# Queue orders of a hybrid recurrence block: from fixed offsets to a modelled occupation of each engine

**Profiler page.** The page is one execution under the profiler, slowest core; times in us unless marked ns, Lnnn a source line. Parts: engine busy times, 40 slices in busy tenths (PEclk is TensorE's granted clock), DMA queues, the critical chain, the costliest instruction groups (busy, mean ns, idle before and its releaser), DMA issues.

```text
span 2294.4 us, 38371 instructions; the slowest of 8 cores (2280.9 to 2294.4 us)
## 1 busy us (share of the span) xinstructions
PE 2113.9 (92%) x11476; PEld 1116.1 (49%) x11476; DVE 1032.2 (45%) x1756; ACT 972.0 (42%) x1459; POOL 564.8 (25%) x671
## 2 busy tenths in 40 slices
PE   6659887898899999999999999999999999999998
PEld 2324443454455544554455455545555455545556
DVE  3634453236443662366235733473247424742323
ACT  3742662246533563256325631563246333642021
POOL 4111011000021414142414241424142313311500
PEclk9869999899899999999999999999999999999999
DMA  9999579776756465656665566557655655556576
GB/s 192 210 197 210 154 165 194 175 208 157 215 164 178 143 183 175 179 145 168 192 179 147 164 196 177 148 149 205 174 161 144 210 164 166 149 172 169 176 202 209
DMA packets 232790, 405.27 MB, mean 177 GB/s; under 512 B 24208, under 2 KB 66704, under 8 KB 232592
## 3 DMA queue, kind: packets, MB, share of 16 engines
q1 hardware_dynamic: 210080, 364.55, 53.9%
q0 software_dynamic: 20880, 36.32, 11.2%
q10 hardware_dynamic: 1632, 1.94, 0.3%
HBM read 385.94 MB, written 53.08 MB: 191 GB/s over the span
## 4 chain that ended last, share of the span: by engine, by line
PE 72%; DVE 7%; issue 7%; DMA 7%; ACT 4%; POOL 2%; SPq 0%; DVEq 0%; ACTq 0%; POOLq 0%
PE psa L812 63%; PE psa L831 3%; PE psa L832 3%; DMA wsc<-wr 3%; DMA wr<-wpk 2%; DMA fa<-xT 2%; DVE fa L1257 1%; DVE fa L1148 1%; PE psa L854 1%; DVE fa L1176 1%; DVE ba L1169 1%; POOL fa L1352 1%; DVE ba L1238 1%; PE psa L871 1%; PE psa L873 1%
## 5 line engine op out<-in xcount | busy, mean ns | idle before, releaser
L812 PE MATMUL psa<-ba,wr 128*128 128x452 bf16 (+3 forms) x8556 | 1681.3, 355 | 18.2 <-DVE ba L1231 9.8
L812 PEld LDWEIGHTS psa<-ba,wr 128*128 128x128 bf16 x8556 | 835.8, 99 | 779.2 <-issue 61.3
L1245 DVE TENSOR_TENSOR ba<-psa,fa 128x452 bf16<-128x452 f32 (+1 forms) x198 | 124.8, 630 | 336.6 <-PE psa L812 300.8
L1352 POOL TENSOR_TENSOR fa<-fa 128x452 f32<-128x452 f32 x160 | 154.9, 968 | 390.8 <-DVE fa L1250 198.8
L1047 ACT ACTIVATE fa<-psa 128x452 f32<-128x452 f32 (+1 forms) x198 | 108.2, 550 | 284.9 <-PE psa L812 284.4
L1198 DVE SCALAR_TENSOR_TENSOR fa<-fa,psa 128x452 f32<-128x452 f32 (+1 forms) x144 | 90.4, 628 | 289.6 <-PE psa L812 277.3
L1042 ACT ACTIVATE fa<-psa 128x452 f32<-128x452 f32 (+1 forms) x144 | 79.0, 550 | 306.2 <-PE psa L812 306.2
L1176 DVE SCALAR_TENSOR_TENSOR fa<-fa,psa 128x128 f32<-128x128 f32 x288 | 99.1, 344 | 82.7 <-PE psa L863 64.3
L1137 POOL TENSOR_TENSOR fa<-fa 128x452 bf16<-128x452 f32 x48 | 56.3, 1174 | 304.9 <-DVE fa L1198 304.9
L1102 POOL TENSOR_TENSOR ba<-fa 128x452 bf16<-128x452 f32 x48 | 59.4, 1238 | 265.8 <-ACT fa L988 179.5
L812 PE MATMUL psa<-fa,wr 128*128 128x452 bf16 (+1 forms) x576 | 117.2, 359 | 3.1 <-DVE fa L1137 3.1
(11 more groups left out here) (91 smaller groups left out, 1880.9 us busy)
## 6 DMA issues: line engine op xcount, KB each, us to landing
wr<-wsc SPq DMA_DIRECT2D x1040, 256.0 KB, 2.8
wr<-wpk POOLq DMA_DIRECT2D x79, 256.0 KB, 15.6
wsc<-wr SPq DMA_DIRECT2D x79, 256.0 KB, 8.5
fa<-xT SPq DMA_DIRECT2D x8, 1808.0 KB, 9.8
wr<-wsc SPq DMA_DIRECT2D x72, 192.0 KB, 2.5
outT<-fa SPq DMA_DIRECT2D x7, 1808.0 KB, 9.4
fa<-wpk POOLq DMA_DIRECT2D x49, 256.0 KB, 8.7
wsc<-fa SPq DMA_DIRECT2D x49, 256.0 KB, 6.9
```

The source lines that it names most:

```text
L812: last = e.matmul(out[:, 0:b - a], lhsT=w.ap(k * 128, (k + 1) * 128), rhs=s.ap(a, b), start=start and k == 0, stop=stop and k == len(src) - 1)
L1245: e.tensor_tensor(out=ACT[i].ap(lo, n), in0=ps[BANK["FU", t, i]][:, 0:n - lo], in1=SG[i % 2].ap(lo, n), op=ALU.mult).then_inc(ac_ok, 1)
L1352: e.tensor_tensor(out=(SQB if p else SQA).ap(0, n - lo), in0=x[kc].ap(lo, n), in1=x[kc].ap(lo, n), op=ALU.mult).then_inc(ps_ok[k], 1)
```

**Starting point.**

- median of 3: 2304.62 us (lowest 2299.37)
- the profiled execution's own time: 2296.05 us
- its span, slowest core: 2294.4 us (cores 2280.9 to 2294.4)
- TensorE busy: 2113.9 us, 92%
- VectorE, ScalarE, GpSimd busy: 1032.2, 972.0, 564.8 us
- chain that ended last: PE 72%, DVE 7%, issue 7%, DMA 7%, ACT 4%, POOL 2%
- granted TensorE clock, mean of the core: 0.969

**Computes.**

```python
# x (8, 4096, 1024), 16 meta tokens in front; 8 heads of 128; D_FF = 2816
u = rmsnorm(h, norm_mix_g)
q_pre, f_pre, i_pre, og_pre, xp, ga, gb = split(u @ w_in)
o = hgrn2_mixer(q_pre, f_pre, i_pre, lb)     # S_t = diag(f_t) S_{t-1} + (1-f_t) i_t^T ; o_t = S_t^T q_t
ya = (rmsnorm_per_head(o, hg_norm_g) * sigmoid(og_pre)) @ w_br_hgrn
yb = pool_mixer(xp, w_pool_grp, pool_scale) @ w_br_pool   # trailing means over 2, 4, 8, 16 frames
h = h + (sigmoid(ga) * ya + sigmoid(gb) * yb) @ w_out
u = rmsnorm(h, norm_ffn_g)
h = h + (silu(u @ w_gate) * (u @ w_up)) @ w_down
out = rmsnorm(h, final_norm_g)               # meta tokens dropped
```

**Patch.** The fixed offsets go. A new table, `planned`, gives for every step of ScalarE, VectorE and GpSimd its engine, its duration, how long it can wait after it is ready (slack), its activation table and what it needs. `Plan` plays the three engines beside TensorE: an engine takes, among the steps that are ready, the one whose ready time plus slack is earliest, and the queues are sorted by the start times that come out. When TensorE's list is made, `chain` places a head's link only when its inputs have been there for MARGIN (0.8 us) in the model, and puts dense steps of the waiting work in front until then. OP of the tile before is no longer at fixed places between the first links but heads the list of that work. The number of instructions and what each of them computes stay as they are. Cut to its core:

```diff
+MARGIN = 0.8
+LOAD_US = 2.3
...
+def planned(kind, t, i):
+    if kind == "th":
+        free = [("dp", t, i - 3)] if i >= 3 else [("dp", t - 1, 6)] if t and i == 0 else all_of("mx", t - 1) if t and i == 1 else \
+            [("OP", t - 1, 7)] if t else all_of("pl", 0, 4) + all_of("hl", 0, 4) if i == 1 else []
+        return "a", 0.55, 2.0, "t", [("F", t, i)] + free
+    if kind == "qs":
+        return "a", 0.55, 3.0, "t", [("Q", t, i), ("th", t, i)]
+    if kind == "thg":
+        return "a", 0.55, 3.5, "t", [("OG", t, i)] + back("osb", t, i, 3)
+    if kind == "ln":
+        return "a", 0.77, 1.0, "e", [("th", t, i)]
+    if kind == "en":
+        return "a", 0.67, 0.0, "e", [("scan", t, i)]
+    if kind == "eb":
+        return "a", 0.58, 0.0, "e", [("en", t, i)]
+    if kind == "sq":
+        return "a", 0.55, 0.5, "", [("O", t, i)] + back("PN", t, i, 2)
+    if kind == "rl":
+        return "a", 0.55, 2.0, "e", [("PN", t, i)] + back("go", t, i, 2)
+    if kind == "rs":
+        return "a", 0.58, 2.0, "e", [("rl", t, i)]
...
+    if kind == "sl":
+        return "a", 0.55, 2.5, "t", [("FG", t, i)] + back("ac", t, i, 2, NFC)
+    if kind in ("lN1", "lN2", "lN3"):
+        g = 8 if norm_groups(kind[1:], t) > 1 else 1
+        prev = {"N1": "u", "N2": "u2", "N3": "fin"}[kind[1:]]
+        return "a", 0.55, 1.0, "e", [(kind[1:], t, g * i + k) for k in range(g)] + (all_of(prev, t - 1) if t and i == 0 else [])
...
+    if kind == "scan":
+        return "v", 1.1, 0.0, "", [("ln", t, i)]
+    if kind == "kb":
+        return "v", 1.2, 0.5, "", [("en", t, i), ("th", t, i)]
+    if kind == "qq":
+        return ("v", 0.65, 0.5, "", [("qs", t, i), ("eb", t, i)]) if t < POOL_FROM else ("p", 1.15, 1.0, "", [("qs", t, i), ("eb", t, i)])
+    if kind == "mk":
+        return "v", 1.17, 0.0, "", [("KA", t, i)]
+    if kind == "ch":
+        return "v", 0.4, 0.0, "", [("P", t, i // 5)] + back("ch", t, i, 1, 40)
+    if kind == "osb":
+        return "v", 0.63, 0.5, "", [("thg", t, i), ("sq", t, i)] + back("go", t, i, 2)
...
+    if kind == "go":
+        return "v", 0.7, 4.0, "", [("rs", t, i), ("osb", t, i)] + ([("BH", t - 1, 7)] if t else [])
...
+    if kind == "res":
+        return "v", 0.63, 2.5, "", [("OP", t, i)]
...
+    if kind == "u":
+        return "v", 0.69, 6.0, "", [("rN1", t, 0)] + ([("GA", t - 1, 7)] if t else [])
+    if kind == "u2":
+        return "v", 0.69, 7.0, "", [("rN2", t, 0)] + ([("FU", t - 1, NFC - 1)] if t else [])
+    if kind == "ac":
+        return "v", 0.63, 2.5, "", [("sl", t, i), ("FU", t, i)] + (all_of("D", t - 1, 24) if t and i == 0 else back("ac", t, i, 1, NFC))
+    if kind == "dd":
+        return "v", 0.62, 2.5, "", [("D", t, 3 * i + 2)]
+    if kind == "fin":
+        return "v", 0.69, 4.0 if t == LAST else 25.0, "", [("rN3", t, i // 8)]
+    k = kind[1:]
+    chunk = 4 * (i // 7) + (0, 1, 0, 2, 0, 3, 0)[i % 7]
+    there = [("X", t, 0)] if k == "N1" else [("res", t, chunk)] if k == "N2" else [("dd", t, chunk)]
+    return "p", 1.0 if i % 7 in (0, 1, 3, 5) else 1.15, 5.0, "", there + (back(kind, t, i, 1, 14) if i else [])
 class Plan:
+    LAT = 0.2
...
+    def expect(self, kind, t, i, more=()):
+        key = (kind, t, i)
+        eng, dur, slack, table, before = planned(kind, t, i)
+        before = [x for x in list(before) + list(more) if x not in self.done]
+        self.info[key] = (eng, dur, slack, table)
+        self.missing[key] = [set(before), self.now if not before else 0.0]
+        for x in before:
+            self.follow.setdefault(x, []).append(key)
+        if not before:
+            self.ready[eng].append((self.now, key))
+    def finish(self, key, end):
+        self.done[key] = end
+        own = self.info[key][0] if key in self.info else None
+        for f in self.follow.pop(key, ()):
+            m = self.missing[f]
+            m[0].discard(key)
+            m[1] = max(m[1], end + (0.05 if own == self.info[f][0] else self.LAT + 0.1))
+            if not m[0]:
+                self.ready[self.info[f][0]].append((m[1], f))
+    def pick(self, eng, limit):
+        now = self.free[eng]
+        if not self.ready[eng]:
+            return None
+        now = max(now, min(r for r, _ in self.ready[eng]))
+        while now <= limit:
+            best = None
+            for r, key in self.ready[eng]:
+                if r <= now:
+                    _, _, slack, table = self.info[key]
+                    due, cost = r + slack, 0.0
+                    if table and table != self.table and eng == "a":
+                        if due - 1.5 + (2.5 if self.hold else 0.0) > now:
+                            continue
+                        cost = 1.3
+                    if best is None or (due + cost, key) < best[0]:
+                        best = ((due + cost, key), r, key, cost)
+            if best:
+                return now, best
+            now = now + 0.1
+        return None
+    def run(self, limit):
+        while True:
+            first = None
+            for eng in "avp":
+                p = self.pick(eng, limit)
+                if p and p[0] <= limit and (first is None or p[0] < first[0]):
+                    first = (p[0], eng, p[1])
+            if first is None:
+                return
+            now, eng, (_, r, key, cost) = first
+            _, dur, _, table = self.info[key]
+            self.ready[eng].remove((r, key))
+            if eng == "a" and table:
+                self.table = table
+                self.hold = key[0] == "ln" or (self.hold and key[0] != "eb")
+            self.start[key] = now
+            self.free[eng] = now + dur + cost + 0.05
+            self.finish(key, now + dur + cost)
+    def inputs(self, kind, t, i, banks=True):
+        if kind in ("XP", "F", "Q", "OG", "GB", "GA"):
+            need = all_of("u", t)
+        elif kind == "V":
+            need = all_of("u", t)
+        elif kind == "GP":
+            need = all_of("pl", t, 4)
+        elif kind == "KA":
+            need = [("kb", t, i), ("qq", t, i)] + back("osb", t, i, 1)
         elif kind == "P":
...
+            need = [("mk", t, i)] + [("vc", t, 4 * (i // 4) + k) for k in range(4)]
         elif kind == "O":
...
+            need = [("ch", t, 5 * i + 3)]
         elif kind == "PN":
...
+            need = [("sq", t, i)] + back("rl", t, i, 1)
+        elif kind == "BP":
+            need = all_of("yc", t, 4)
         elif kind == "BH":
...
+            need = all_of("go", t)
+        elif kind == "OP":
+            need = all_of("mx", t)
+        elif kind in ("FG", "FU"):
+            need = all_of("u2", t)
+        elif kind == "D":
+            need = all_of("ac", t, (8, 16, NFC)[i % 3])
+        elif norm_groups(kind, t) > 1:
+            need = [("q" + kind, t, i)]
+        else:
+            need = [("s" + kind, t, 13)]
+        need = list(need)
+        if not banks:
+            return need
+        if kind in DENSE and not (kind == "D" and i % 3):
+            n = 4 if self.mm_left else NDENSE
+            for k in range(len(groups_in_banks(kind, t, i))):
+                b = self.held.get((self.at + k) % n)
+                if b:
+                    need.append(reader(*b))
+        elif (kind, t) in NORM_MM and i == 0 and 4 in self.held:
+            need.append(reader(*self.held[4]))
...
+        return need
+    def when(self, step, margin, banks=True):
+        need = self.inputs(*step, banks)
+        if any(x not in self.done for x in need):
+            return None
+        return max([self.done[x] for x in need] + [0.0]) + self.LAT + (margin if need else 0.0)
+    def ready_by_now(self, step, margin):
+        self.run(self.now)
+        w = self.when(step, margin, step[0] not in DENSE)
+        return w is not None and w <= self.now
+    def place(self, kind, t, i, margin=0.0):
+        step = (kind, t, i)
+        limit = self.now
+        self.run(limit)
+        while self.when(step, margin) is None:
+            limit += 0.5
+            assert limit < self.now + 200, (step, [x for x in self.inputs(*step) if x not in self.done])
+            self.run(limit)
+        begin = max(self.now, self.when(step, margin))
...
+        self.now = end = begin + pe_time(kind, t, i)
+        self.units = [end if x is None else x for x in self.units]
+        self.start[step] = begin
+        self.steps.append(step)
+        self.claim(kind, t, i)
+        self.finish(step, end)
...
+    def norms_due(self):
+        for t in range(NH, NT):
+            if ("X", t, 0) not in self.done and ("fin", t - NH, 7) in self.done:
+                self.finish(("X", t, 0), self.done["fin", t - NH, 7] + 32.0)
+        while self.pending and self.ready_by_now(self.pending[0], MARGIN):
+            self.place(*self.pending.pop(0))
     def put(self, kind, t, i):
...
+        self.norms_due()
+        self.place(kind, t, i)
...
+        work = outp + down[6:] + up
         def fill(k):
             for _ in range(k):
```

(273 more changed lines are left out.)

164 lines of the change are left out of this document (55 added, 109 removed).

**Effect.** The kernel now needs 4.0% less time.

The kernel became faster: it took 2207.21 and 2209.88 us against 2298.57 to 2304.62 us before, a ratio of 0.9599 with a 95% interval of 0.9564 to 0.9634, or 92 us.

What follows compares the result with a forecast made beforehand. TensorE was taken to bound the kernel, 2113.9 of 2294.4 us busy. Taking 30 us off O waits and 14 off early idle time, with 2 given back, made 42 off 2304.6: 2262 us, range 2225 to 2303.

Steps and rivals of the forecast that it cites:

- The side: Whole kernel: it would get faster; chances 0.44 faster by over 2%, 0.49 within 2%, 0.07 slower by over 2%.
- the term for the steady tiles: From 500 to 2200 us: O waits at their steady rate make 46 us, of which 30 us would go.
- which wait would go: On TensorE: the largest single wait is O's for the scaled states from VectorE, 73.3 us in 32 waits.
- the reason named for the O waits: On VectorE: four final-norm scalings, 2.48 us, which nothing on TensorE waits for, were queued ahead of a head's mask.
- the early part: From 140 to 500 us: of 55 us idle only 14 counted as gain, since DMA engines are full up to 250.
- new waits: On TensorE: new collisions (GpSimd's windows, bank reuse) would give 2 us of the gain back.
- The other side: In 8 tiles: dense steps run out, GP and the merge stand uncovered about 5 us each, leaving 2304 us.

**Why the prediction was wrong.**

The forecast was 2262 us with a range of 2225 to 2303; the measured ratio of 0.9599 stands for 2209 us, below the range. The side was right, but the forecast gain of 42 us is less than half of the measured 92. The step that failed is the term for the steady tiles, 30 us where 71 were measured.

**The main cause of the outcome** is the order of the queues of VectorE, ScalarE and GpSimd as a whole. With TensorE's old order of projections and links and only the newly modelled queues the kernel took 2210.5 us against 2290.5 (0.9632); with TensorE's new list and the queues still sorted by fixed offsets it took 2258.8 (0.9845); with both the ratio is 0.9599. The two parts overlap: the list is worth 1.5 points by itself and 0.3, within the noise, on top of the new queues. New queues bring with them other places for the norm sums in TensorE's list and for the stores and the loads of x in SyncE's queue; these were not run apart, nor were VectorE's and GpSimd's queues. With ScalarE's queue back on its old offsets the kernel took 2220.8 us (0.9708), so that queue carries a small part.

Within the queues, along TensorE's new list, three orders can be compared: fixed offsets 2258.8 us, a model that knows when each engine is occupied but not what is urgent 2239.0 us (0.9773), and the same model with the slacks 2208.5 us (0.9599). The slacks, which say how long a step may wait, are worth the larger step, 30 us. That engines run their queues strictly in order, as the Trainium skill says of ScalarE, VectorE and GpSimd in "PSUM — Partial Sum Buffer", section "Engine vs sequencer instructions", agrees with what the traces show: where a step of GpSimd waited 19.8 us for its input, GpSimd ran nothing else meanwhile.

**Right: which wait would go.** TensorE was the bound, and the largest wait was that of the link O for VectorE's scaled states. It fell from 73.3 us in 32 waits to 9.8 us in 7, and in 750 to 2000 from 33.0 us to nothing.

**Wrong: the term for the steady tiles.** The sum took 30 us from 500 us on, a part of the O waits alone. From the first KA of tile 2 (491 us before, 476 after) to the end the gain was 71 us. Of these, 55 lie between the first KA of tile 3 (743 and 722) and that of tile 8 (1926 and 1850), where the period of a tile fell from 236.5 to 225.5 us. TensorE in these five tiles, before and after:

```profile
743.09:1925.65 1182.56, 1140.24 (x6252) 603.80 (x6251) 550.77 (x891) 522.04 (x780) 377.31 (x381) 0.99 0.59 170
722.12:1849.70 1127.58, 1123.91 (x6251) 602.63 (x6250) 544.21 (x891) 585.05 (x830) 380.94 (x381) 1.00 0.64 179
```

First, idle time gave 38.6 of the 55 us (42.3 to 3.7): nearly all of it went, not two thirds of one wait. Short waits for the output scaling (KA, 4.3 us in 11 waits over 750 to 2000) and for norm sums (5.6 us in 5) went with O's. Second, the clock gave 10.3 us: behind each O wait of 4.13 us the granted clock fell from the upper to the lower of its two levels (2.4 and 1.2 GHz) for a time, with a mean of 0.70 to 0.85 over the next 10 us, and this cost 1.5 to 3.0 us in each tile; the changed kernel has no dip there. Third, some 6 us that are left are busy time as well. They may be waits hidden in busy time; this is an estimate and not shown one by one. A matmul of 452 columns takes 0.35 us but the next starts 0.19 us after it (64 of them took 12.38 us), so in the profile a stall under 0.16 us is not idle time, and a longer one shows 0.16 us too short. The Trainium skill gives N/2.4 + 2.5 ns for the isolated gap from one matmul to the next ("TensorE: Matmul & The Clock Gate", section "Back-to-back issue gap"), which makes an estimate of 190.8 ns for 452 columns, and the trace agrees: (12.38 - 0.35)/63 is 0.191 us. The same section gives about 131 ns at 512 columns for a stream of weight loads and matmuls; here such a stream took 0.216 us for each at 512 columns, and the measurement decides.

Over the whole span the core went from 2294.4 to 2208.3 us, 86.1 less: 47.8 from idle time and 38.3 from busy time, for the same 11476 matmuls. Its mean granted clock rose from 0.969 to 0.978; as full-speed time missing that is 71 us of 2294.4 and 49 us of 2208.3. The forecast counted only idle time.

**Open in part: the reason named for the O waits.** The forecast named one reason, four final-norm scalings queued ahead of a mask. Of O's 33.0 us in 750 to 2000, 20.6 are one wait of 4.13 us in each of five tiles, at the head whose mask stood behind four such scalings. The other four stood a little later, still ahead of the scaled states. All eight took about 4.8 us of VectorE there (an estimate: 2.40 us for the first four and 0.6 for each of the others, by the starts of the steps behind them), more than the wait. With the scalings moved behind the mask in the kernel before, but four of them still ahead of the scaled states, this wait was 3.26 us. So the four ahead of the mask are worth 0.87 us of it; no run took all eight away, and what they cost together stays open. Another 11.4 us are six waits of about 1.9 us, one in a tile, at a head where no final-norm scaling stood in the way. The kernel with the scalings moved was 2.3% slower as a whole, because the later store delayed the load of x and with it GpSimd's sums: TensorE waited 30.2 us for them instead of 5.6. In the changed kernel, scalings taken as soon as they are ready took 2218.6 us (0.9666 against 0.9599, with overlapping intervals), and P, not O, waited.

**Right in its number by luck: the early part.** 14 us were counted up to 500 us, out of 55 us of idle time there, since the DMA engines were full up to 250. The gain at the first KA of tile 2 was 15 us (none at that of tile 1, 245 and 246 us). But it did not come out of idle time, which was 105 us up to that point in both kernels: O's waits fell from 29.2 to 9.8 us there and the waits for the norm's squares rose from 31.4 to 48.9. TensorE's busy time fell, from 385.7 to 371.5 us for 1893 and 1894 matmuls, at a mean granted clock of 0.91 and 0.92.

**Too small: new waits.** 2 us were put down. The waits for the squares rose by 17.5 us up to the first KA of tile 2, one of 21.9 us among them. **The other side did not happen:** the dense steps did not run out; TensorE was idle for 0.2 to 1.7 us in each of the five stretches of 250 us from 750 on.

**What to carry to other kernels.**

When queues are ordered by hand, take the total of the idle time in the steady stage as what a better order can win, not the longest wait alone: here 45.0 us in 1250 became 3.8. Then add the clock's dips, which idle time does not show: here another 10.3 us. Do not count on this in every stage: the early idle time stayed at 105 us, and only the waits in it changed. Place the steps of all engines in one model, with occupation and above all with urgency: moving one group alone pushed a store, a load and another engine's queue behind it. A rule that fills a gap until an input is ready won 1.5 points while the queues were poor, and hardly anything once they were good.

**What the runs showed of the hardware that was not expected.**

ScalarE got busier while the kernel got faster: 1527 instructions instead of 1459 and 1054.4 us busy instead of 972.0, all 68 of the extra ones table loads of 1.283 us (87 us). So the number of instructions did change, in the table loads alone. One moment of the changed kernel (start, us, line):

```profile
1026.53 0.54 ACT L1181 ACTIVATE fa<-psa 128x452 f32<-128x452 f32 x1
1027.09 1.28 ACT L1146 ACT_TABLE_LOAD   x1
1028.38 0.55 ACT L1146 ACTIVATE fa<-psa 128x452 f32<-128x452 f32 x1
1028.95 1.28 ACT L1181 ACT_TABLE_LOAD   x1
1030.24 0.55 ACT L1181 ACTIVATE fa<-psa 128x452 f32<-128x452 f32 x1
1030.81 1.28 ACT L1149 ACT_TABLE_LOAD   x1
```

Three switches within 5.0 us, each about 1.3 us from the end of one activation to the start of the next, and TensorE was idle for only 0.2 us between 1026 and 1032. With the new queues on TensorE's old order there were only 12 more loads (1471 instructions), at 0.9632, and with ScalarE's queue back on its offsets none (1459), at 0.9708; so the extra loads come where the model orders ScalarE along the new list, and are not what made the kernel fast. The Trainium skill puts a switch at about 2.66 us, 1283 ns of load and 1380 ns of drain ("ScalarE: Activation LUTs", section "What ACT_TABLE_LOAD costs"); the load agrees with the trace, the drain does not show between these instructions, so here the measured 1.3 us holds.
